# Weights handed over tile by tile, and scratch in blocks whose part for each partition is contiguous

**Profile.** How to read it: one execution, slowest core, us unless ns; L and a number is a source line. 1 busy time by engine, 2 the same in 40 slices (tenths; PEclk the granted TensorE clock), 3 DMA queues, 4 the chain that set the end, 5 groups by cost and what they waited for, 6 DMA issues and landing times. The chain is left out here.

```text
span 830.3 us, 14357 instructions; the slowest of 8 cores (817.1 to 830.3 us)
## 1 busy us (share of the span) xinstructions
PE 753.6 (91%) x5490; PEld 656.6 (79%) x5490; DVE 515.4 (62%) x1088; ACT 387.2 (47%) x790; POOL 150.0 (18%) x154
## 2 busy tenths in 40 slices
PE   4899999999959999998999989997988779997788
PEld 3899997888848888877888888996988646776766
DVE  3545543433443757699999976871344559999751
ACT  4555532322323687766323264434424457775530
POOL 1100001552320442444000401100030200001320
PEclk9999999999989999999999989997998969999899
DMA  7644324323263344444324688989989163172531
GB/s 201 206 117 126 115 41 124 92 77 102 77 146 83 101 135 122 117 125 127 110 72 123 174 246 216 265 213 219 229 203 256 52 171 103 52 248 70 203 102 51
DMA packets 156633, 116.51 MB, mean 140 GB/s; under 512 B 24722, under 2 KB 134290, under 8 KB 156562
## 3 DMA queue, kind: packets, MB, share of 16 engines
q1 hardware_dynamic: 156564, 115.59, 50.9%
HBM read 79.38 MB, written 35.13 MB: 138 GB/s over the span
## 5 line engine op out<-in xcount | busy, mean ns | idle before, releaser
L58 PE MATMUL ap_ps<-ap_w_hi,h_hi 128*128 128x260 f32 (+1 forms) x400 | 134.0, 335 | 10.6 <-DVE ap_w_lo L398 9.2
L60 PE MATMUL ap_ps<-ap_w_hi,h_lo 128*128 128x260 f32 (+1 forms) x400 | 131.2, 328 | 0.0
L59 PE MATMUL ap_ps<-ap_w_lo,h_hi 128*128 128x260 f32 (+1 forms) x400 | 130.6, 327 | 0.0
L58 PE MATMUL cd_ps<-h_hi,kv_hi 128*128 128x512 f32 x256 | 104.6, 409 | 3.1 <-DVEq L1299 3.1
L60 PE MATMUL cd_ps<-h_hi,kv_lo 128*128 128x512 f32 x256 | 101.1, 395 | 0.0
L59 PE MATMUL cd_ps<-h_lo,kv_hi 128*128 128x512 f32 x256 | 100.7, 393 | 0.0
L58 PEld LDWEIGHTS ap_ps<-ap_w_hi,h_hi 128*128 128x128 f32 x400 | 77.1, 193 | 17.4 <-DVE ap_w_lo L398 5.9
L1173 DVE SCALAR_TENSOR_TENSOR cd_acc<-cd_ps,taps,cd_acc 128x512 f32<-128x512 f32 (+2 forms) x96 | 71.8, 748 | 20.3 <-ACT cd_acc L989 17.9
L60 PEld LDWEIGHTS ap_ps<-ap_w_hi,h_lo 128*128 128x128 f32 x400 | 76.9, 192 | 6.4
L59 PEld LDWEIGHTS ap_ps<-ap_w_lo,h_hi 128*128 128x128 f32 x400 | 77.0, 192 | 5.9
L1010 ACT ACTIVATE cd_silu<-cd_acc 128x512 f32<-128x512 f32 (+1 forms) x36 | 22.0, 610 | 85.1 <-DVE cd_acc L1173 85.1
(11 more groups left out here) (283 smaller groups left out, 1804.0 us busy)
## 6 DMA issues: line engine op xcount, KB each, us to landing
w_stage<-in_w_in SPq DMA_DIRECT2D x52, 512.0 KB, 7.1
early_left<-in_x SPq DMA_DIRECT2D x16, 512.0 KB, 5.3
k_s<-early_left SPq DMA_DIRECT2D x32, 256.0 KB, 2.8
a_s<-cd_out_t SPq DMA_DIRECT2D x32, 256.0 KB, 2.9
early_keys<-k_s SPq DMA_DIRECT2D x24, 256.0 KB, 7.1
v_s<-ap_v_out SPq DMA_DIRECT2D x16, 256.0 KB, 2.8
kt_s<-cd_KT_u SPq DMA_DIRECT2D x16, 256.0 KB, 2.1
lt_s<-cd_LT_u SPq DMA_DIRECT2D x16, 256.0 KB, 2.4
```

What stands on the lines that cost most here:

```text
L58: nc.tensor.matmul(out, w_hi, x_hi, start=first, stop=False)
L59: nc.tensor.matmul(out, w_hi, x_lo, start=False, stop=False)
L60: return nc.tensor.matmul(out, w_lo, x_hi, start=False, stop=last)
```

**Timings so far.**

| what | before |
|---|---|
| time, median of 3 runs | 832.76 us (831.11 to 835.83) |
| the profiled execution: its time, and the span of its slowest core (core 3) | 832.06 us, 830.3 us |
| spans of cores 0 to 7 | 817.3, 829.9, 818.9, 830.3, 829.2, 817.6, 817.1, 829.3 us |
| TensorE matmul busy | 753.6 us (91%) |
| VectorE, ScalarE, GpSimd busy | 515.4, 387.2, 150.0 us |
| packets of the transfers, bytes | 156633, 116.51 MB |
| packets under 512 B; under 2 KB | 24722; 134290 |
| share of the 16 transfer engines, 500 to 600 us (core 3) | 0.90, 228 GB/s |

**Computes.**

```python
h = rms_norm(x, norm_w)
proj = h @ w_in                                   # [2048, 1024] @ [1024, 6152]
(qkv_a, z_a, a_in, b_in, q_b, k_b, v_b, z_b, gate_a, gate_b) = jnp.split(proj, IN_SPLIT_IDX, axis=-1)

# branch A: gated DeltaNet
qkv_a = jax.nn.silu(causal_depthwise_conv(qkv_a, conv_w))
q_a, k_a, v_a = jnp.split(qkv_a, 3, axis=-1)      # q_a, k_a are then l2-normalised per head
o_a = chunk_gated_delta_rule(q_a, k_a, v_a, g, beta)
y_a = (rms_norm(o_a, dn_norm_w) * jax.nn.silu(z_a)) @ w_out_a

# branch B: differential attention, 4 heads
o_b = diff_attention(rms_norm(q_b, q_norm_w), rms_norm(k_b, k_norm_w), v_b, lam)
y_b = (rms_norm(o_b, da_norm_w) * (1.0 - LAMBDA_INIT) * jax.nn.silu(z_b)) @ w_out_b

y = jax.nn.sigmoid(gate_a) * y_a + jax.nn.sigmoid(gate_b) * y_b
return x + y @ w_out
```

**Patch.**

`w_in` is no longer handed over whole. The host passes three arrays for the first phase (cut in pieces of two row blocks, with the logit columns put in front of the value columns) and one array of all 128-column tiles, each laid out by partition. The scratch tensors for values (`v_s`), for keys and values of branch A (`a_s`) and for its queries (`qa_s`) get shapes in which one load reads one contiguous run for each partition. The store of values of branch B writes four runs of 512 bytes for each partition where it wrote one of 2 KB. The number and order of all other transfers stay, except that four small loads of 8 logit columns fall away.

```diff
+CHAN_COLS = [WIDTH + j * P for j in range(2 * HEADS)] + [j * P for j in range(HEADS)]
+CHAN_COLS += [3 * WIDTH + j * P for j in range(HEADS)] + [COL_ZB + j * P for j in range(HEADS)]
+CHAN_COLS += [COL_GA + j * P for j in range(2 * D_MODEL // P)]
...
-        w_loads = {V_: 32, K_: 48, Q_: 64}
+        w_loads = {V_: 16, K_: 32, Q_: 48}
+        w_src = {V_: ins["w_attn_v"], K_: ins["w_attn_k"], Q_: ins["w_attn_q"]}
...
-                    at = LOGITS if cat == V_ else 0
-                    if cat == V_:
-                        with nc.allow_non_contiguous_dma(reason="8 logit columns, once"):
-                            sp.dma_start(w_raw[:, j, :, 0:LOGITS], w_v[:, rows, COL_AB:COL_AB + LOGITS]).then_inc(s_w[j], 16)
-                    sp.dma_start(w_raw[:, j, :, at:at + WIDTH], w_v[:, rows, cols[cat]:cols[cat] + WIDTH]).then_inc(s_w[j], 16)
+                    sp.dma_start(w_raw[:, j, :, 0:width[cat]], w_src[cat][j]).then_inc(s_w[j], 16)
 
             def load_chan(i):
-                sp.dma_start(k.chan_raw[:, i], w_v[:, :, CHAN_FIRST[i]:CHAN_FIRST[i] + P]).then_inc(k.s_chan[i], 16)
+                sp.dma_start(k.chan_raw[:, i], ins["w_chan"][CHAN_COLS.index(CHAN_FIRST[i])]).then_inc(k.s_chan[i], 16)
...
-                    sp.dma_start(v_s[t * P:(t + 1) * P, :], v_out[:, n % 2]).then_inc(s_vst[n % 2], 16)
+                    sp.dma_start(v_s[:, :, t, :].rearrange("h p d -> p h d"), v_out[:, n % 2].rearrange("p (h d) -> p h d", d=HEAD)).then_inc(s_vst[n % 2], 16)
...
-                sp.dma_start(w_raw[:, p % RAW], w_v[:, :, tile_col[p]:tile_col[p] + P]).then_inc(s_w[p % RAW], 16)
+                sp.dma_start(w_raw[:, p % RAW], ins["w_chan"][CHAN_COLS.index(tile_col[p])]).then_inc(s_w[p % RAW], 16)
...
-                dst = s.qa[turn.tile] if turn.mine else s.a[turn.tile, turn.group * NB:(turn.group + 1) * NB, :]
-                sp.dma_start(dst.rearrange("(b p) d -> p b d", p=P), out_t[:, v % OUT_RING, 0:turn.width // P]).then_inc(s_st[v % OUT_RING], 16)
+                dst = s.qa[turn.tile] if turn.mine else s.a[turn.tile, turn.group]
+                sp.dma_start(dst, out_t[:, v % OUT_RING, 0:turn.width // P]).then_inc(s_st[v % OUT_RING], 16)
...
-                    sp.dma_start(K[n % 2][:, i], s.a[i, n * NB:(n + 1) * NB, :].rearrange("(q p) d -> p q d", p=P)).then_inc(s_k[n], 16)
+                    sp.dma_start(K[n % 2][:, i], s.a[i, n]).then_inc(s_k[n], 16)
...
-                    sp.dma_start(V[n % 2][:, i], s.a[HEADS + i, n * NB:(n + 1) * NB, :].rearrange("(q p) d -> p q d", p=P)).then_inc(s_v[n], 16)
+                    sp.dma_start(V[n % 2][:, i], s.a[HEADS + i, n]).then_inc(s_v[n], 16)
...
-                sp.dma_start(Qt[:, i], s.qa[i].rearrange("(q p) d -> p q d", p=P)).then_inc(s_q, 16)
+                sp.dma_start(Qt[:, i], s.qa[i]).then_inc(s_q, 16)
...
-        sp.dma_start(self.values[h % 2][:, :, :], v_s[:, h * HEAD:(h + 1) * HEAD].rearrange("(t p) n -> p t n", p=P)).then_inc(self.s_v[h % 2], 16)
+        sp.dma_start(self.values[h % 2][:, :, :], v_s[h]).then_inc(self.s_v[h % 2], 16)
...
-    v_s = s.v = scratch("v_s", (SEQ, WIDTH))
-    s.a = scratch("a_s", (2 * HEADS, SEQ, HEAD))
-    s.qa = scratch("qa_s", (HEADS, OWN, HEAD))
+    v_s = s.v = scratch("v_s", (HEADS, P, TT, HEAD))
+    s.a = scratch("a_s", (2 * HEADS, TG, P, NB // P, HEAD))
+    s.qa = scratch("qa_s", (HEADS, P, OT, HEAD))
...
+    by_pieces = lambda w: _np.ascontiguousarray(w.reshape(KT // 2, 2, P, w.shape[1]).transpose(0, 2, 1, 3))
+    shared["w_attn_v"] = by_pieces(_np.concatenate([w_in[:, COL_AB:COL_AB + 2 * HEADS], w_in[:, COL_V:COL_V + WIDTH]], axis=1))
+    shared["w_attn_k"] = by_pieces(w_in[:, COL_K:COL_K + WIDTH])
+    shared["w_attn_q"] = by_pieces(w_in[:, COL_Q:COL_Q + WIDTH])
+    shared["w_chan"] = _np.stack([w_in[:, col:col + P].reshape(KT, P, P).transpose(1, 0, 2) for col in CHAN_COLS])
```

More of the change, by code:

```diff
@@ L143, in tensor, with phase_attn_proj @@
                                   start=True, stop=True).then_inc(self.s_mm, 1)
-def phase_attn_proj(nc, k, ins, h_hi, h_lo, w_in, q_s, k_s, v_s):
+def phase_attn_proj(nc, k, ins, h_hi, h_lo, q_s, k_s, v_s):
     X_RING = 4
@@ L205, in phase_attn_proj @@
         block = ctx.enter_context(nc.Block())
-        w_v = w_in.rearrange("(c p) n -> p c n", p=P)
-        cols = {K_: COL_K, V_: COL_V, Q_: COL_Q}
         width = {V_: VW, K_: WIDTH, Q_: WIDTH}
-        w_loads = {V_: 32, K_: 48, Q_: 64}
+        w_loads = {V_: 16, K_: 32, Q_: 48}
+        w_src = {V_: ins["w_attn_v"], K_: ins["w_attn_k"], Q_: ins["w_attn_q"]}
         heads = lambda ap: ap.rearrange("p (g d) -> p g d", d=QK)
@@ L223, in load_w @@
                 for j in pieces:
-                    rows = slice(j * PIECE, (j + 1) * PIECE)
                     if cat:
                         sp.wait_ge(s_wlo, (cat - 1) * PIECES + j + 1)
-                    at = LOGITS if cat == V_ else 0
-                    if cat == V_:
-                        with nc.allow_non_contiguous_dma(reason="8 logit columns, once"):
-                            sp.dma_start(w_raw[:, j, :, 0:LOGITS], w_v[:, rows, COL_AB:COL_AB + LOGITS]).then_inc(s_w[j], 16)
-                    sp.dma_start(w_raw[:, j, :, at:at + WIDTH], w_v[:, rows, cols[cat]:cols[cat] + WIDTH]).then_inc(s_w[j], 16)
+                    sp.dma_start(w_raw[:, j, :, 0:width[cat]], w_src[cat][j]).then_inc(s_w[j], 16)
             def load_chan(i):
-                sp.dma_start(k.chan_raw[:, i], w_v[:, :, CHAN_FIRST[i]:CHAN_FIRST[i] + P]).then_inc(k.s_chan[i], 16)
+                sp.dma_start(k.chan_raw[:, i], ins["w_chan"][CHAN_COLS.index(CHAN_FIRST[i])]).then_inc(k.s_chan[i], 16)
             def load_x(t):
@@ L539, in _, with phase_chan_delta @@
             transpose(len(tiles) - 1)
-def phase_chan_delta(nc, k, ins, h_hi, h_lo, release_h, w_in, key_bias, s):
+def phase_chan_delta(nc, k, ins, h_hi, h_lo, release_h, key_bias, s):
     HALO = TAPS - 1
@@ L2300, in build @@
             k.chan_raw = k.w_stage[:, 0:CHAN_RAW * KT * P].rearrange("p (i c n) -> p i c n", i=CHAN_RAW, c=KT)
-            phase_attn_proj(nc, k, ins, h_hi, h_lo, ins["w_in"], q_s, k_s, v_s)
-            phase_chan_delta(nc, k, ins, h_hi, h_lo, release_h, ins["w_in"], ins["key_bias"], s)
+            phase_attn_proj(nc, k, ins, h_hi, h_lo, q_s, k_s, v_s)
+            phase_chan_delta(nc, k, ins, h_hi, h_lo, release_h, ins["key_bias"], s)
         masks.close()
@@ L2323 @@
     nc = _bacc.Bacc("TRN2", target_bir_lowering=False, num_devices=CORES, dynamic_dma_scratch_size=1024)
-    shared = {name: _np.ascontiguousarray(inputs[name]) for name in _WEIGHTS}
+    shared = {name: _np.ascontiguousarray(inputs[name]) for name in _WEIGHTS if name != "w_in"}
+    w_in = _np.asarray(inputs["w_in"])
+    by_pieces = lambda w: _np.ascontiguousarray(w.reshape(KT // 2, 2, P, w.shape[1]).transpose(0, 2, 1, 3))
[3 more added lines that the diff above has]
+    shared["w_chan"] = _np.stack([w_in[:, col:col + P].reshape(KT, P, P).transpose(1, 0, 2) for col in CHAN_COLS])
     x = _np.asarray(inputs["x"])[0]
```

**Predicted.** TensorE was taken to bound the kernel, busy for 753.6 of 830.3 us. From 832.8 us, 11.4 us (5.4 stall, 6 clock) and 3.4 us for shorter loads elsewhere were taken off, giving 818 us, range 804 to 830 us in 8 of 10 cases.

**Outcome.** The edit saved 1.2% of the run time.

| comparison on one chip | before | whole change | ratio, 95% interval |
|---|---|---|---|
| first | 833.75 us | 823.92 us | 0.9877 (0.9835 to 0.9919) |
| again, with the second set of experiments | 833.32 us | 825.58 us | 0.9931 (0.9896 to 0.9966) |

The kernel is faster by 0.7 to 1.2%, that is by 6 to 10 us. (Ratios and intervals leave out executions in which one die ran at a visibly lower clock; the medians of all executions do not, so the two columns of medians need not give the ratio exactly.)

A forecast was written before the change was run, and what follows sets the result against it.

The forecast's parts named there:

- the 6.46 us block of the queue behind the load of values: Near 610 us, slowest core: 512-byte runs block the next issue, delaying weight tile and ScalarE; removing it saves TensorE's 5.4 us.
- Which place loses, and what hangs on it: Near 610 us, slowest core: ScalarE waits 10.8 us for a weight tile, its copies come late, TensorE stops for 5.4 us.
- The clock term: Same stretch, slowest core: granted clock 0.91 against 0.96 on core 0; 0.05 of 120 us gives 6 us more.
- The gain elsewhere, 3 to 4 us: Shorter loads of first weight pieces, and of weight tiles and keys between 500 and 600 us, save an estimated 3 to 4 us.
- Stores of values in 512-byte runs cost nothing: Value stores, 512-byte runs where they were 2 KB, are issued while TensorE is busy nearly all the time; counted as nothing.
- The rival that the engines are limited by bytes alone: The 16 engines are limited by bytes, not runs: blockage stays, time near 831 us; chance of within 0.5% 0.17.
- The rival that a denser TensorE is clocked lower: Sooner loads make TensorE denser; clock falls 0.01 over 754 busy us, adding 8 us, about 841 us; slower by over 0.5%: 0.07.

**Why the prediction held in its number and failed in its mechanism.**

The prediction was 818 us with a range of 804 to 830 us; measured were 823.92 us and, again, 825.58 us. The range held. The gain was put too high: 14.8 us were forecast, 9.8 and 7.7 us measured by the medians, and 5.8 us by the ratio of the second comparison. That the number still fell in the range owes something to luck: 11.4 of its 14.8 us were to come from removing a block that the runs show to be hardly worth anything.

- **Main cause of the measured outcome.** Fewer and longer runs in the weight tiles, and less surely in branch A's scratch, made the transfers of the crowded stretch cheaper. Between 500 and 640 us the 16 transfer engines were busy for 91% of the time on the slowest core, at 226 GB/s; with the change they were busy for 83%, at 234 GB/s. The queue was then further ahead when it came to the 1 MB load of values near 610 us, and the weight tile behind that load landed sooner after it: the load was issued 5.4 instead of 3.4 us before ScalarE was free for the tile, and from this issue to the tile's landing it took 11.7 instead of 14.2 us. ScalarE's wait fell from 10.8 to 6.3 us and TensorE's stall behind it from 5.4 to 1.0 us. The number that shows the cause is that of the whole change with its weight tiles cut in 512-byte runs again, each tile in one closed 512 KB place: 832.47 us beside 833.32 us before (ratio 0.9997, 0.9975 to 1.0019) and 825.58 us for the whole change on the same chip (0.9931, 0.9896 to 0.9966), with the stall back at 5.7 us. The part of branch A's scratch is smaller and less firm: alone it left the time as it was (ratio 0.999, 0.9959 to 1.0021), though the later core of each pair ended 1.8 us sooner (0.7 to 2.9).
- **The step that failed: that the 6.46 us block of the queue behind the load of values is what makes the tile late.** The prediction removed the whole stall of 5.4 us by removing this block. With the values alone laid out in 8 KB runs the block fell to 0.43 us, the stall was still 4.6 us, and the kernel took 834.93 us beside 831.24 us. With weight tiles and branch A's scratch alone the block stayed at 6.47 us, the stall fell to 0.5 us, and the kernel took 826.19 us beside 833.32 us. The block is a symptom of transfer engines that are busy anyway: the tile that was issued 3.4 us sooner took 2.9 us longer (10.1 us to landing instead of 7.2). Over the 72 cores of nine kernels the mean stall is 1.4 us where this block is longer than 1.5 us and 1.4 us where it is shorter.
- **Which place loses, and what hangs on it: right.** The stall near 615 us, 5.4 us, was the largest single idle time of TensorE in the chunked rule on the slowest core, and its removal was counted at 5.4 us; 4.4 us came.
- **The clock term: mis-sized.** 6 us were expected from the granted clock of the stretch rising from 0.91 to that of the early cores, 0.96, over all its 120 us. It rose to 0.94, and over the whole span TensorE's busy time fell by 2.4 us. The size could be read before: the same 5490 matmuls took 753.6 us on core 3 and 751.5 us on core 0, so the whole difference in clock between these two cores was worth 2.1 us, and 4.8 us between the mean of the four late cores (754.0 us) and that of the four early ones (749.2 us).
- **The gain elsewhere, 3 to 4 us: right in direction.** On the slowest core TensorE's idle time from 500 to 640 us fell by 7.1 us (14.8 to 7.7), of which 4.4 us is the stall above; 2.7 us is the rest. Outside that stretch its idle time rose by 0.7 us; at the start of attention one wait grew from 5.0 to 5.8 us. Whether a core that comes earlier to that place gives part of its gain back there is not shown: over the slowest cores of all nine kernels this wait lies between 2.8 and 7.9 us.
- **Stores of values in 512-byte runs cost nothing: not shown.** The kernel that had only these stores and the load with longer runs that they allow was slower by 0.1 to 0.9%, and the later core of each pair ended 2.0 us later (0.8 to 3.3). What in it costs this was not tested: the store and the load were not timed apart.
- **The rival that the engines are limited by bytes alone: wrong.** The bytes stayed at 116.51 MB, and the share of the transfer engines from 500 to 640 us fell from 0.91 to 0.80 in the mean of the eight cores, while they moved 233 GB/s instead of 229. The Trainium skill, "DMA: Bandwidth & Descriptors", section "Specifications", puts the smallest transfer for line rate at 512 bytes. The trace does not agree for these loads: with everything else of the change in place, weight tiles in 512-byte runs give a share of 0.84 and 832.47 us, in 4 KB runs 0.80 and 825.58 us, so here the measurement decides.
- **The rival that a denser TensorE is clocked lower: wrong.** The granted clock of the cores was 0.964 to 0.977 before and 0.970 to 0.977 after.

What stays open: whether weight tiles and branch A's scratch together do more than the sum of the two. On the slowest core each alone gives nothing clear, and both together about 7 us by the medians (826.19 beside 833.32 us; ratio 0.989, 0.976 to 1.002); by the later core of each pair they give 2.1 us (0.8 to 3.4), 1.8 us (0.7 to 2.9) and together 6.1 us (4.5 to 7.6). How much one run costs was not measured by itself, and the pieces of weights of the first phase were not timed alone.

**What to carry to other kernels.**

Where the transfer engines are near full for a long stretch, count runs as well as bytes, and judge the loads of the whole stretch together: one of them made cheaper can show nothing on the slowest core (ratios 0.9998 and 0.999 here, though the later core of each pair ended about 2 us sooner), and two of them about 1%. A queue that stands before a late load is not yet the cause of its lateness; compare issue to landing with and without the block, look at how far ahead of the need the queue is when it gets there, and do both on all cores, since one slowest core can mislead. Then look at the cores that end late: they set the time.

**What the runs showed that was not expected.**

Cores end in pairs. Before, in the profiled execution, cores 0 and 1 ended at 817.3 and 829.9 us, 2 and 3 at 818.9 and 830.3, 5 and 4 at 817.6 and 829.2, 6 and 7 at 817.1 and 829.3: one early and one late in each. It is not always the same one. Over 42 executions of the kernel before on two chips the two cores of a pair ended more than 5 us apart in 166 of 168 cases, 10.5 us in the mean. Over the 28 on one of these chips the spans of the two cores of a pair run against each other, with correlations of -0.63, -0.72, -0.67 and -0.47, while no other two cores are below -0.40; over the 14 on the other they are -0.84, -0.53, -0.79 and -0.82, with one other pair at -0.59. In the mean of the 28 the earlier one ends at 816.7 us and the later at 827.0 us, though both run the same program on as many bytes. With the whole change (8 executions) they end at 815.1 and 822.0 us, beside 817.6 and 828.4 us before on that chip (14 executions): the later core gains 6.3 us, the earlier 2.5.

That the two share something in the path of their transfers was not tested apart. The Trainium skill, "HBM Reference", section "Specifications (TRN2)", says that the two cores of a memory domain share its bandwidth; the pairs above are in line with it, and no run here singles it out as their cause. If it is so, a core that gets ahead of its neighbour leaves it the worse place, and a prediction from the slowest core alone, as this one, takes the early core's time for a floor that the late one can reach: it came to 822, not to 817 us.
